# Depthwise convolution on TensorE in two halves of 64 stationary columns, and one more channel tile moved there from VectorE

**Profile.** The page is one execution under the profiler, slowest core; times in us unless marked ns, Lnnn a source line. Parts: engine busy times, 40 slices in busy tenths (PEclk is TensorE's granted clock), DMA queues, the critical chain, the costliest instruction groups (busy, mean ns, idle before and its releaser), DMA issues.

```text
span 2673.7 us, 44409 instructions
## 1 busy us (share of the span) xinstructions
PE 2627.4 (98%) x17900; PEld 2583.5 (97%) x17900; DVE 2220.9 (83%) x2709; ACT 960.9 (36%) x1589; POOL 1492.9 (56%) x1184
## 2 busy tenths in 40 slices
PE   8999999999999999999999999999999999999998
PEld 8999899999999999999999999989999999999998
DVE  8998668999999898766777777887899999989875
ACT  4001635444444434331221221242544444443433
POOL 5222486777777569862112122117577777765995
PEclk9999999999999999999999999999999999999999
DMA  5222254222222433231111111115411222243231
GB/s 160 56 56 48 48 213 135 75 75 74 75 75 75 190 100 118 67 113 45 49 41 49 41 49 33 49 49 202 142 71 72 75 75 72 72 193 111 83 101 71
DMA packets 154075, 233.92 MB, mean 87 GB/s; under 512 B 69264, under 2 KB 104080, under 8 KB 153872
## 3 DMA queue, kind: packets, MB, share of 16 engines
q1 hardware_dynamic: 81680, 158.36, 17.6%
q10 hardware_dynamic: 72192, 72.73, 8.1%
HBM read 171.86 MB, written 59.20 MB: 86 GB/s over the span
## 4 chain that ended last, share of the span: by engine, by line
PE 89%; DVE 9%; issue 1%; ACT 0%; DMA 0%; POOL 0%; DVEq 0%; ACTq 0%; POOLq 0%
PE BANKS L1281 36%; PE BANKS L1375 13%; PE BANKS L1607 13%; PE BANKS L1241 12%; PE BANKS L1881 3%; PE BANKS L1425 3%; PE BANKS L1663 2%; PE BANKS L1651 1%; PE BANKS L1566 1%; DVE XL L2617 1%; DVE HGA L3242 1%; PE BANKS L1708 1%; DVE XB_B L3084 1%; PE BANKS L1718 1%; DVE BANKS L2705 0%
## 5 line engine op out<-in xcount | busy, mean ns | idle before, releaser
L1281 PE MATMUL BANKS<-XB_A,OPS 128*128 128x288 f32 x3432 | 510.7, 297 | 0.2 <-ACT U L2264 0.2
L1281 PEld LDWEIGHTS BANKS<-XB_A,OPS 128*128 128x128 f32 x3432 | 473.1, 189 | 3.8 <-issue 1.3
L1281 PE MATMUL BANKS<-XB_B,OPS 128*128 128x288 f32 x2904 | 437.0, 296 | 0.0
L996 POOL TENSOR_TENSOR SMALL<-WRAW 128x1 f32<-128x1 f32 x76 | 21.5, 283 | 707.1 <-PE BANKS L1607 455.8
L1281 PEld LDWEIGHTS BANKS<-XB_B,OPS 128*128 128x128 f32 x2904 | 403.8, 189 | 0.0
L3033 DVE SCALAR_TENSOR_TENSOR C<-U,HGA,C 128x1168 f32<-128x1168 f32 x176 | 273.8, 1576 | 35.7 <-ACT C L2283 34.1
L1026 POOL TENSOR_TENSOR OPS<-RAW,OPS 128x512 fp32r<-128x512 f32 x126 | 164.0, 1315 | 199.9 <-ACT OPS L2190 199.9
L1026 POOL TENSOR_TENSOR OPS<-TMP,OPS 128x512 fp32r<-128x512 f32 x168 | 223.2, 1338 | 51.4 <-ACT OPS L2190 51.4
L3105 DVE TENSOR_TENSOR X<-BANKS,X 128x576 f32<-128x576 f32 x224 | 167.8, 750 | 68.2 <-PE BANKS L1375 68.0
L2190 ACT ACTIVATE OPS<-TMP 128x512 fp32r<-128x512 f32 x168 | 106.3, 634 | 283.7 <-POOL TMP L1020 180.3
L999 POOL TENSOR_TENSOR WL<-WRAW,WH 128x1024 fp32r<-128x1024 f32 x76 | 188.4, 2479 | 6.1
(11 more groups left out here) (368 smaller groups left out, 6060.6 us busy)
## 6 DMA issues: line engine op xcount, KB each, us to landing
RAW<-in_w SPq DMA_DIRECT2D x84, 512.0 KB, 4.3
WRAW<-in_w SPq DMA_DIRECT2D x68, 512.0 KB, 3.5
g_kept<-C ACTq DMA_DIRECT2D x44, 512.0 KB, 2.6
x_kept<-X ACTq DMA_DIRECT2D x24, 576.0 KB, 2.8
XB_BF<-x_kept SPq DMA_DIRECT2D x16, 576.0 KB, 8.0
XB_BF<-g_kept SPq DMA_DIRECT2D x32, 288.0 KB, 5.0
WAY_BF<-g_kept SPq DMA_DIRECT2D x32, 288.0 KB, 4.8
WRAW<-in_w SPq DMA_DIRECT2D x32, 256.0 KB, 3.0
```

What stands on the lines that cost most here:

```text
L1281: ins = nc.tensor.matmul(out[:, cols], w[:, a, p, :], x[:, b, cols], start=s in OPENS and p == 0 and q == 0, stop=p == PAIRS - 1 and q == ...
```

**Timings so far.**

| | us |
|---|---|
| median of three runs | 2678.91 |
| lowest and highest | 2675.21, 2679.96 |
| span of the profiled execution | 2673.7 |
| TensorE busy with matmuls | 2627.4 (98%) |
| VectorE busy | 2220.9 (83%) |
| ScalarE busy | 960.9 (36%) |
| GpSimd busy | 1492.9 (56%) |

**Task.**

```python
def conv_module(h, buf, w_pw1, b_pw1, w_dw, b_dw, ln_g, ln_b, w_pw2, b_pw2):
    u = h @ w_pw1 + b_pw1
    a, gt = jnp.split(u, 2, axis=-1)
    glu = a * jax.nn.sigmoid(gt)
    xp = jnp.concatenate([buf.astype(glu.dtype), glu], axis=1)
    new_buf = xp[:, xp.shape[1] - (CONV_K - 1):]
    y = causal_dwconv(xp, w_dw, b_dw)
    y = jax.nn.silu(layernorm(y, ln_g, ln_b))
    return y @ w_pw2 + b_pw2, new_buf
```

**Patch.** It does five things.

1. `convolved` issues for each group and t two matmuls, one for partitions 0 to 63 of the result and one for 64 to 127, each with 64 stationary columns over all 128 rows and 40 moving columns, without the repeats. A tile has 128 program matmuls instead of 64.
2. Tile 4 joins `TOEPLITZ`; its taps leave VectorE, and its blocks stand in V5. The three brackets become four.
3. The parts ahead of k steps are three instead of seven: 12, 10 and 10 groups ahead of steps 0, 2 and 4.
4. GLU homes come from a table, `GLU_HOME`, instead of c % 3, and the waits on them count by `GLU_RANK`. Orders on VectorE and ScalarE are rewritten to match.
5. The unused place `NONE` leaves `PW1`, and with it the idle products ahead of the second projection change their bank.

```diff
-TOEPLITZ = (1, 3, 5, 6, 7)
+TOEPLITZ = (1, 3, 4, 5, 6, 7)
+GLU_HOME = (0, 1, 2, 1, 0, 1, 0, 1)
+GLU_RANK = [GLU_HOME[:_c].count(_b) for _c, _b in enumerate(GLU_HOME)]
...
-PW1 += [("G", KD - 1), ("V", KD - 1), ("C", KD - 2), ("C", KD - 1), ("MEAN", 0), ("VAR", 0), ("NONE", 0)]
+PW1 += [("G", KD - 1), ("V", KD - 1), ("C", KD - 2), ("C", KD - 1), ("MEAN", 0), ("VAR", 0)]
...
                     at = g % BANK_GROUPS * COLS
-                    times = min(3, (512 - at) // COLS)
-                    out = PS[:, n % 2 * NCH + g // BANK_GROUPS, at:at + times * COLS].rearrange(
-                        "p (r b) -> p r b", r=times)
                     for t in range(2):
-                        blocks_of = xt[t][:, g, :].rearrange("p (r b) -> p r b", r=1).broadcast_to([P, times, COLS])
-                        ins = nc.tensor.matmul(out, wt[:, g, t, :], blocks_of, start=t == 0, stop=t == 1,
-                                               skip_group_check=True)
+                        for own in (slice(0, P // 2), slice(P // 2, P)):
+                            ins = nc.tensor.matmul(PS[own, n % 2 * NCH + g // BANK_GROUPS, at:at + COLS],
+                                                   wt[:, g, t, own], xt[t][:, g, :], start=t == 0, stop=t == 1,
+                                                   skip_group_check=True)
...
-            PARTS = (0, 6, 11, 16, 20, 24, 28, 32)
+            PARTS = {0: (0, 12), 2: (12, 22), 4: (22, 32)}
             def with_conv(c):
-                return lambda k: convolved(c, PARTS[k], PARTS[k + 1]) if k < KD - 1 else None
+                return lambda k: convolved(c, *PARTS[k]) if k in PARTS else None
...
             def history_in(c):
                 if c >= 3:
-                    act.wait_ge(glu_free[c % 3], c // 3)
-                    act.wait_ge(cache_out[c % 3], 32 * (c // 3))
+                    act.wait_ge(glu_free[GLU_HOME[c]], GLU_RANK[c])
+                    act.wait_ge(cache_out[GLU_HOME[c]], 32 * GLU_RANK[c])
...
             def first_of_sum():
                 act.wait_ge(mg_rdy, 1)
-                act.wait_ge(taps_done, 1)
-                act.wait_ge(glu_free[2], 2)
-                act.wait_ge(cache_out[2], 64)
+                act.wait_ge(taps_done, 2)
+                act.wait_ge(glu_free[2], 1)
+                act.wait_ge(cache_out[2], 32)
```

More of the change, by code:

```diff
@@ L1547, in _ @@
             variance(2)
-            free_slot(T_PW2 + 1)
[L1549 to L1553, removed]
-            pe.wait_ge(w_split, U_PW2 + 2)
-            free_slot(T_PW2)
+            free_slot(T_PW2)
+            idle_products(2, ps_bank(T_PW2, 2))
+            spread_norm(1)
+            idle_products(1, ps_bank(T_PW2, 2))
+            spread_norm(2)
+            idle_products(3, ps_bank(T_PW2, 2))
+            pe.wait_ge(w_split, U_PW2 + 2)
+            free_slot(T_PW2 + 1)
             def ln_row(j, c, k):
@@ L2059, in _ @@
             history_out(2)
+            history_in(3)
+            sigmoid(3)
             new_streams(1)
-            history_in(3)
             history_in(4)
-            sigmoid(3)
             history_out(3)
+            history_in(5)
             sigmoid(4)
@@ L2067, in _ @@
             history_out(4)
+            sigmoid(5)
             new_streams(3)
-            history_in(5)
             history_in(6)
-            sigmoid(5)
+            by_blocks(4)
             history_out(5)
+            history_in(7)
             sigmoid(6)
+            new_streams(4)
             by_blocks(5)
+            first_of_sum()
             history_out(6)
+            sigmoid(7)
             new_streams(5)
-            history_in(7)
-            first_of_sum()
-            sigmoid(7)
             full(act, pw1_tile("V", KD - 1))
@@ L2093, in _ @@
             for b in range(3):
-                act.wait_ge(cache_out[b], 32 * len(range(b, KD, 3)))
+                act.wait_ge(cache_out[b], 32 * GLU_HOME.count(b))
             def ln_squares(c, k0=0, k1=KD):
@@ L2661, in glu_parts @@
             def glu_parts(c):
-                glu = GLUS[c % 3]
+                glu = GLUS[GLU_HOME[c]]
                 return (X[:, c, :], X[:, c, SEQ:T].rearrange("p (b s) -> p b s", b=NB), glu,
@@ L2709, in taps @@
                     dve.sem_inc(taps_done, 1)
-                    dve.sem_inc(glu_free[c % 3], 1)
+                    dve.sem_inc(glu_free[GLU_HOME[c]], 1)
             def forward(c):
@@ L2745, in _ @@
             forward(1)
-            taps(0, 12, 13)
             gate_in(2)
-            taps(0, 13, CONV_K)
+            taps(0, 12, 22)
             glu_of(2)
+            taps(0, 22, CONV_K)
+            gate_in(3)
             back(1)
-            taps(2, 0, 4)
-            gate_in(3)
-            taps(2, 4, 11)
             glu_of(3)
             forward(3)
-            taps(2, 11, 12)
             gate_in(4)
-            taps(2, 12, CONV_K)
+            taps(2, 0, 10)
             glu_of(4)
+            forward(4)
+            taps(2, 10, 11)
+            gate_in(5)
             back(3)
-            taps(4, 0, 3)
-            gate_in(5)
-            taps(4, 3, 10)
+            taps(2, 11, 20)
             glu_of(5)
             forward(5)
-            taps(4, 10, 11)
+            taps(2, 20, 21)
             gate_in(6)
-            taps(4, 11, CONV_K)
+            back(4)
+            taps(2, 21, CONV_K)
             glu_of(6)
             forward(6)
+            gate_in(7)
             back(5)
-            gate_in(7)
             glu_of(7)
@@ L2826, in _ @@
             dve.wait_ge(yc_rdy, NCH * KD)
-            dve.sem_inc(ps_free[T_MEAN % 2], 2)
+            dve.sem_inc(ps_free[T_MEAN % 2], 1)
             for k in range(KD):
```

10 lines of the change are left out of this document (5 added, 5 removed).

**Estimate beforehand.** TensorE's own work was taken to bound the kernel, a record's price being set by its 128-column load. Terms -13.6, -4.1 and -6.2 sum to -23.9 us, giving 2655 us, in a range of 2645 to 2680.

**Outcome.** Run time went down by 0.71%.

| | us |
|---|---|
| changed kernel, median of 4 runs (lowest, highest) | 2657.99 (2656.68, 2661.12) |
| kernel before, median of 4 runs beside them (lowest, highest) | 2679.43 (2675.21, 2680.99) |
| ratio, 95% interval | 0.9929 (0.9916 to 0.9941) |
| span of the profiled execution, before | 2673.7 |
| span of the profiled execution, after | 2659.3 |

The change made the kernel 21.4 us faster; by the interval of the ratio, 15.8 to 22.5. 2655.0 was predicted, in a range of 2645 to 2680: 3 us off, and 21.4 us gained instead of 23.9. The spans differ by 14.4 us only. The other 7 lie in which executions were profiled: the one of after took 2661.12 us, the slowest of its four and 3.1 above their median. The one of before has a span of 2673.7; with the 1.8 us that the other one has beyond its span that is about 2675.5, 3.9 under its median.

The account below looks back on a forecast made before the run.

Parts of the forecast that it names:

- all three terms: Savings on TensorE: -13.6 us at V7's end, -4.1 from tile 6 to tile 7, -6.2 in tile 7 with the mean.
- A pair's price: Block products: one record of each half, loading and multiplying side by side, takes 0.053 us; 128 pairs a tile.
- A part: Block products: going over to halves and back costs 0.3 us a part beyond its records, bounds 0.1 and 0.5.
- Tiles 1, 3, 4, 5: Blocks inside V products: four tiles cost 32.3 us where tiles 1, 3, 5 cost 45.9, -13.6 us at V7's end.
- From tile 6 to tile 7: After V7: TensorE waits 3 us for tile 7's weights, so 14.3 us becomes 10.2, -4.1 us.
- Tile 7 and the mean: Tile 7's blocks with the mean's products between take 12.0 us instead of 18.2, -6.2 us.
- Rival 3: Clock falls in thin work of tiles 6 and 7: tile 7 and mean +8 to +12 us, 2665 us; chance 0.10.
- What was booked as zero: Tile 4 leaving VectorE, weight reloads, history DMAs with GLU homes, GpSimd's tile sum and the idle products' bank: nothing each.
- rival 2: Block products: something more per matmul, a pair at 0.070 to 0.085 us, 2666 to 2676 us; chance 0.11.
- Rival 1: Block products: halves load in turn, 0.107 us a pair, +14, 2693 us, slower; chance 0.14.
- Rival 4: Block products: a half's load waits for the other half's product, 0.174 us a pair, +66, 2745 us; chance 0.03.

Follow-up runs that it names:

- the kernel with tile 4's move: Changed kernel with the whole 128-column records of before, keeping tile 4 by blocks and three parts: 2691.23 us, 1.0051 of the kernel before.
- the repeat: The changed kernel as it is, timed again beside later runs: 2658.02 us, 0.9931 of the kernel before.
- halves in the old order: Kernel before with only the block products as halves; seven parts and tile 4 on VectorE's taps stay: 2669.94 us, 0.9978 of the kernel before.
- idle products: Changed kernel with eight unused products of 512 columns between tile 6's and tile 7's blocks: 2660.17 us, 0.9932 of the kernel before.
- seven-part quarters: Changed kernel with quarters of 32 columns in seven parts in tiles 1 to 5, halves in tiles 6 and 7: 2654.76 us, 0.9919 of before.

**Why the prediction was right, and where it was off.**

**The bound and the path: right.** TensorE sets the pace, and what the block products save reaches the end: -16.7 us in the trace at the end of tile 7, with all three terms of the forecast's sign and each smaller than forecast, and the medians at 0.9929 and 0.9931.

**A pair's price, the one open question: the mechanism right, the size off.** 0.053 us was taken, "side by side and by the column"; it measured 0.0599 (tile 6, 7.67 us for 128). Side by side is shown twice: 115 ns a pair where the halves don't alternate, and 99.4 where two multiplies of some 95 each go into a pair. By the column it is nearly: whole records 113 ns in tile 6 of the kernel with tile 4's move (14.45 for 128), a half behind its own half 57.5. The prediction's 107 for a whole record was already 5 ns too low: it is near the 106 of 16 records and the 2.59 / 24 = 108 of a part, and tile 6's own row gave 14.28 / 128 = 112. Over 768 pairs these 7 ns are 5 us, partly made up below.

**A part: right.** 0.3 us taken. In the changed kernel 8.46 - 128 x 0.0599 = 0.8 us for three, some 0.27; one part a tile gives 0.37 for its only one, and 0.2 for each more. Whole records pay nothing: the distance of two parts before was 3.83 us, 20 records at 0.113 and a product group of 12.48 / 8 = 1.56 leave 0.0. The 0.1 that the prediction read there belonged to the records.

**Tiles 1, 3, 4, 5: -13.6 forecast, -11.1 measured**, which is the pair's price: 8.46 us a tile for 7.75, with 0.3 back at the first wait.

**From tile 6 to tile 7: -4.1 forecast, -2.4 measured.** That TensorE would wait for tile 7's weights was right; the wait is 4.2 us, not 3. Tile WT_END in the trace of after, its last row and ScalarE's DMAs (durations in ns, first and last start; landing):

```profile
L774 ACTq DMA_DIRECT2D WT_END<-taps_padded x4: 360/918/1142, 254.7 to 257.0; - x4
...
DMA to landing us min/median/max: 2.8/4.2/5.7
```

257.0 + 5.7 is 262.7, and the blocks start at 262.85. In the repeat (257.0 + 5.4, start 262.48) and in four more traces the same sum meets the start within 0.15 us. With the halves in the old order it comes out 0.5 late, so the longest landing need not be that of the last DMA. The prediction added the median of the earlier trace rows; eight DMAs must land, and the maximum, 5.9 there, is the term that was wanted.

**Tile 7 and the mean: -6.2 forecast, -3.7 measured.** The clock took 2.0 of the missing 2.5 (5.90 us against 3.93 with idle products), the pair's price the rest. Rival 3 had chance 0.10 and +8 to +12 us; the fall came, with a sixth to a quarter of that cost, since it was over before the first 128 records were. The forecast left it out.

**What was booked as zero.** Tile 4's taps, the GLU homes and the order cost nothing, right, and no wait for the reloads or the history shows. But "nothing" holds only for the whole change. The halves alone bring 6.9 us: TensorE stood still 2.65 us in all before, and with cheap records and the old order 10.3 us (4.9 and 1.3, 2.7, 1.3) ahead of tile 6. The prediction checked that VectorE would not become the bound after the change; it did not ask what the same check says without tile 4's move, which is where that move earns its place.

**The rivals.** At 0.0599 a pair rival 2 (from 0.070) did not come. Rival 1 (0.107 a pair, +14 us) is nearly what the same records give in another order: 0.115 a pair, +16.3. The price it named exists, and the alternation in the change avoids it. Rival 4 (2745) is out. The Trainium skill ("TensorE: Matmul & The Clock Gate", Part 3) lets loads overlap running products only with differing row groups. Here all 128 rows are in use in every record. With 120 moving columns two products of some 95 ns and two loads take 99.4 ns, so the loads lie beside running products; four records of 32 columns take 41.5 ns together. The trace disagrees with it. With 64 rows instead of 128 the time of tile 6 is the same to 0.01 us.

**The sum: close to the median in part by luck.** -23.9 was forecast, and the trace has -17.2 up to tile 7: the three terms missed by 2.5, 1.7 and 2.5 us, all to the same side. The medians have -21.4, and -18.3 in the repeat; the interval of the first, 15.8 to 22.5, holds the 17.2 too. No run shows that the 4 us between 17.2 and 21.4 belong to the change. Its later phases run the instructions of before, and between the last two columns of the table they take 750.8 us before, 752.5 in the changed kernel's profiled execution and 751.0 in the repeat's. So the forecast came closer to the median than its terms were to the trace, and that is chance.

**What to carry to other kernels.**

A product with few moving columns can be bound by its weight load: here whole f32 records of up to 120 moving columns took 106 to 113 ns. Split by output columns into halves that alternate, they loaded and multiplied side by side, at half the price (59.9 ns), while the same halves one after the other gained nothing (115). Before making such a change, ask which engine ends last once the records are cheap, and keep at a product's head whatever covers another engine's reading of the bank. And where kernels differ by a few us, compare the times of one landmark after another in their traces: a gain that appears behind the stage that was changed isn't shown to be the change's.

**What was not expected of the hardware.**

- Four records of 32 stationary columns in turn take 41.5 ns, 10.4 each; with 32 or 128 rows alike. Sustained, TensorE got 128 records with their loads in 3.7 to 4.55 us, one lot behind each 16 KB packet of the instruction queue. The halves' pace, 128 in 3.8 us, is close to that, and 256 of them went through without a stop behind a long product; how many more would is not tried.
- The clock fell to 0.50 1.8 us into a stand of 4.2 us between thin records and was back 4.4 us after the stand ended; with products in the stand it did not fall. It did fall in 1780 to 1820 us in both traces of the changed kernel and in several others, not in before's, the idle products' or the seven-part quarters'. Of these the last two have the same waits of 2.2 and 1.7 us there as the changed kernel. Why in one and not in another stays open. Between the third and the fourth column of the table lie 100.2 us in the kernel with idle products, which has none, and 102.3 in the repeat, which has the most: as much as the edits under study.
- Tile 1's blocks in seven parts of quarters waited 2.79 us instead of 1.25, for VectorE: two short taps of 128 columns took 1.16 and 2.41 us, for 0.48 and 0.45 in the changed kernel. Whether that has to do with the change isn't known.
